# A seventh buffer for the experts' gate and up weights, and another order of the modulation products in attention

### What does this kernel compute?

```python
def adaln_terms(c, w_ada, b_ada):
    mod = jax.nn.silu(c) @ w_ada + b_ada
    return [m[:, None, :] for m in jnp.split(mod, 6, axis=-1)]
...
    xp = xp + mp[2] * merge_branches(attn_p, gm_p, ga, gb, w_proj_attn[l], w_proj_gmlp[l], w_out[l])
...
    hid = jax.nn.silu(jnp.einsum('td,edf->tef', t, w_gate[sl])) * jnp.einsum('td,edf->tef', t, w_up[sl])
    hid = hid * gate[:, sl, None].astype(hid.dtype)
    out = out + jnp.einsum('tef,efd->td', hid, w_down[sl])
...
    xp = xp + mp[5] * hierarchical_moe(modulate(xp, norm_ffn_g[l], mp[3], mp[4]), w_router_group[l], ...)
```

### What does the change do?

- `x2` of the four prompt tiles is stored to the output `y_p` during the routing, after each tile of `t2_rows` is stored. Its place in the arena (`at(0, GU)`) becomes a seventh buffer for gate and up weights. The tiles are read back into that place when position 27, the last to use the buffer, is done with it; the last block's residual products wait for them.
- The buffers of gate and up are numbered anew, so that the first loads take them in another order; down keeps six buffers.
- In attention the second half of a modulation product stands after the transposes of the first or second tile of probabilities, not after all of them. In groups with an odd number the first half stands before the gate block and not behind it.

```diff
@@ -94,7 +94,8 @@
 N_ITEMS = -(-2 * TOK // SB)
 SKIP = 8192.0
 
-BUFFERS = 6
+GU_BUFFERS = 7
+DN_BUFFERS = 6
 X_BUFFERS = 4
 
 
@@ -471,8 +472,8 @@
 
         GU, DN = KD * 2 * DE, 2 * D
         w_gu = [w.rearrange("p (k n) -> p k n", k=KD) for w in (
-            ring[:, 0, 0:GU], at(7168, GU), ring[:, 2, 0:GU], ring[:, 1, 0:GU],
-            hT.rearrange("p k n -> p (k n)")[:, 0:GU], at(21504, GU))]
+            ring[:, 0, 0:GU], at(7168, GU), hT.rearrange("p k n -> p (k n)")[:, 0:GU], at(21504, GU),
+            ring[:, 1, 0:GU], ring[:, 2, 0:GU], at(0, GU))]
         w_dn = [at(o, DN).rearrange("p (f n) -> p f n", f=2) for o in (11264, 13312, 15360, 17408, 5120, 25600)]
         x_rows = at(27648, X_BUFFERS * 512).rearrange("p (b n) -> p b n", b=X_BUFFERS)
         y_rows = at(29696, 1024).rearrange("p (b n) -> p b n", b=2)
@@ -494,8 +495,10 @@
         bank_full = [sem(f"bank_full{b}") for b in range(8)]
         bank_free = [sem(f"bank_free{b}") for b in range(8)]
         banks = Banks(bank_full, bank_free)
-        ring_full = [sem(f"ring_full{i}") for i in range(RING + 1)]
-        const_in = sem("const_in")
+        ring_full = [sem(name) for name in ("ring_full0_then_gu_got6", "ring_full1_then_x2_back0",
+                                          "ring_full2_then_x2_back1", "ring_full3_then_x2_back2")]
+        const_in = sem("const_then_x2_kept_then_x2_back3")
+        x2_kept = (const_in, 16 + 16 * NT)
         c_in = sem("c_in_then_s_kept")
         s_kept = (c_in, 16 + 32)
         const2_in = sem("const2_then_s_picked_in")
@@ -545,8 +548,14 @@
         over_counted, over_codes, over_hot_ready = sem("over_counted"), sem("over_codes"), sem("over_hot_ready")
         over_summed, over_rows_ready, over_turned, over_ready = (
             sem("over_summed"), sem("over_rows_ready"), sem("over_turned"), sem("over_ready"))
-        gu_got = [sem(f"gu_got{k}") for k in range(BUFFERS)]
-        dn_got = [sem(f"dn_got{k}") for k in range(BUFFERS)]
+        gu_got = [*(sem(f"gu_got{k}") for k in range(GU_BUFFERS - 1)), ring_full[0]]
+
+        def gu_loaded(pos):
+
+            k = pos % GU_BUFFERS
+            return gu_got[k], 16 * (pos // GU_BUFFERS + 1 + (SLOTS.count(0) if k == GU_BUFFERS - 1 else 0))
+
+        dn_got = [sem(f"dn_got{k}") for k in range(DN_BUFFERS)]
         x_got = [*(sem(f"x_got{i}") for i in range(X_BUFFERS - 1)), ki_in[2]]
 
         def rows_got(b):
@@ -604,6 +613,10 @@
         def sample_columns(rows):
 
             return rows.rearrange("b (q n) -> (b q) n", q=16)
+
+        def x2_back(t):
+
+            return (const_in, x2_kept[1] + 16) if t == NT - 1 else (ring_full[t + 1], 16 * (SLOTS.count(t + 1) + 1))
 
         def lone_wait(engine, semaphore, value, passed):
 
@@ -1012,7 +1025,8 @@
                     for a in range(4):
                         mm = pe.transpose(psum[:, b, a * P:(a + 1) * P], soft[g % 2][:, a, c * P:(c + 1) * P], ident)
                     banks.filled(mm, ("probsT", g, c))
-                ada_half(4 + g, 6 + (qb + 1) % 2, 1)
+                    if c == min(qb, 1):
+                        ada_half(4 + g, 6 + (qb + 1) % 2, 1)
                 if jp == 0:
                     banks.begin(pe, ("att", qb), 6 + qb % 2)
                 for c in range(qb + 1):
@@ -1032,8 +1046,11 @@
             mixing_products()
             gate_block(0)
             for g in range(N_GROUPS):
-                gate_block(g + 1)
+                if g % 2 == 0:
+                    gate_block(g + 1)
                 ada_half(4 + g, 6 + (g // 2 + 1) % 2, 0)
+                if g % 2:
+                    gate_block(g + 1)
                 if g + 1 < N_GROUPS:
                     att_scores(g + 1)
                 att_values(g)
@@ -1330,13 +1347,13 @@
                 if b < N_SCATTERED:
                     pos, _, first, _ = BLOCKS[b]
                     if first:
-                        pe.wait_ge(gu_got[pos % BUFFERS], 16 * (pos // BUFFERS + 1))
+                        pe.wait_ge(*gu_loaded(pos))
                     pe.wait_ge(xT_out, b + 1)
                     if b >= 2:
                         pe.wait_ge(hidden_done, b - 1)
                     if b == 3:
                         over_items()
-                    gate_up(p, w_gu[pos % BUFFERS], gu_full)
+                    gate_up(p, w_gu[pos % GU_BUFFERS], gu_full)
                     if b == 0:
                         gate_items()
                         over_code()
@@ -1356,13 +1373,13 @@
                 if b >= 1:
                     pos, _, first, _ = BLOCKS[b - 1]
                     if first:
-                        pe.wait_ge(dn_got[pos % BUFFERS], 16 * (pos // BUFFERS + 1))
+                        pe.wait_ge(dn_got[pos % DN_BUFFERS], 16 * (pos // DN_BUFFERS + 1))
                     pe.wait_ge(hT_out, b)
                     if b == 2:
                         banks.wait_drained(pe, "gate_items")
                     if b >= 3:
                         pe.wait_ge(y_out, b - 2)
-                    down(1 - p, w_dn[pos % BUFFERS], y_full)
+                    down(1 - p, w_dn[pos % DN_BUFFERS], y_full)
 
             def pe_pair(at):
                 for name in (("last", 0), ("last", 1), ("last", 2), ("last", NT - 1, 0), ("last", NT - 1, 1)):
@@ -1372,7 +1389,7 @@
                     x_transposes(j, j, over_xT)
                     pe.wait_ge(over_xT_out, at(2, j + 1))
                     pe.wait_ge(over_w[j], at(32, 32))
-                    gate_up(j, w_gu[2 + j], over_gu)
+                    gate_up(j, w_gu[j], over_gu)
                     lone_wait(pe, over_hidden, at(2, j + 1), over_passed)
                     hidden_transposes(j, over_hT)
                     pe.wait_ge(over_hT_out, at(2, j + 1))
@@ -1381,6 +1398,8 @@
 
             def last_residual(t, h):
 
+                if h == 0:
+                    pe.wait_ge(*x2_back(t))
                 if h == 0 or t == NT - 1:
                     name = ("last", t, h) if t == NT - 1 else ("last", t)
                     banks.begin(pe, name, *((LAST_BANK[t] + h,) if t == NT - 1 else (LAST_BANK[t], LAST_BANK[t] + 1)))
@@ -1395,8 +1414,8 @@
                 last_rows(t, 0)
                 banks.filled(last_rows(t, 1), ("last", t))
 
-            b, k = N_SCATTERED, LAST_POS % BUFFERS
-            pe.wait_ge(gu_got[k], 16 * (LAST_POS // BUFFERS + 1))
+            b, k, k_dn = N_SCATTERED, LAST_POS % GU_BUFFERS, LAST_POS % DN_BUFFERS
+            pe.wait_ge(*gu_loaded(LAST_POS))
             pe.wait_ge(xT_out, b + 1)
             pe.wait_ge(hidden_done, b - 1)
             gate_up(LAST_P, w_gu[k], gu_full)
@@ -1408,10 +1427,10 @@
             last_residual(0, 1)
             pe.wait_ge(over_ready, 1)
             n_steps = over_steps(pe)
-            pe.wait_ge(dn_got[k], 16 * (LAST_POS // BUFFERS + 1))
+            pe.wait_ge(dn_got[k_dn], 16 * (LAST_POS // DN_BUFFERS + 1))
             pe.wait_ge(hT_out, b + 1)
             pe.wait_ge(y_out, b - 1)
-            down(LAST_P, w_dn[k], y_full)
+            down(LAST_P, w_dn[k_dn], y_full)
             last_residual(1, 0)
 
 
@@ -1512,36 +1531,42 @@
             for k in range(4):
                 load_down(k, k, dn_got[k])
             banks.wait_full(sp, last_use["O0"])
-            load_gate_up(2, 2, gu_got[2])
+            load_gate_up(5, 5, gu_got[5])
             sp.wait_ge(t2_ready, 2)
             load_down(4, 4, dn_got[4])
             load_down(5, 5, dn_got[5])
             banks.wait_full(sp, last_use["O1"])
-            load_gate_up(3, 3, gu_got[3])
+            load_gate_up(4, 4, gu_got[4])
             sp.wait_ge(t2_stored[0], 16 * 3)
-            load_gate_up(4, 4, gu_got[4])
+            load_gate_up(2, 2, gu_got[2])
             sp.wait_ge(items_ready, 1)
             sp.wait_ge(exp_ready2, T5)
             banks.wait_full(sp, ("adaP", 11))
             sp.wait_ge(x_got[0], 16)
             banks.wait_drained(sp, "order")
             banks.wait_full(sp, "gate_sums")
-            load_gate_up(5, 5, gu_got[5])
+            load_gate_up(3, 3, gu_got[3])
             def next_down(pos, expert):
-                sp.wait_ge(y_full, LAST_BLOCK[pos - BUFFERS] + 1)
-                load_down(pos % BUFFERS, expert, dn_got[pos % BUFFERS])
+                sp.wait_ge(y_full, LAST_BLOCK[pos - DN_BUFFERS] + 1)
+                load_down(pos % DN_BUFFERS, expert, dn_got[pos % DN_BUFFERS])
 
             for pos in range(FIRST, NE):
-                k = pos % BUFFERS
+                k = pos % GU_BUFFERS
                 expert = sp.value_load(order[0:1, RANK_AT[pos]:RANK_AT[pos] + 1], min_val=FIRST, max_val=NE - 1)
                 if pos == LAST_POS:
                     next_down(pos - 1, previous)
-                sp.wait_ge(gu_full, LAST_BLOCK[pos - BUFFERS] + 1)
+                if pos < GU_BUFFERS:
+                    sp.wait_ge(*x2_kept)
+                else:
+                    sp.wait_ge(gu_full, LAST_BLOCK[pos - GU_BUFFERS] + 1)
                 load_gate_up(k, expert, gu_got[k])
```

(7 more changed lines are left out.)

### What does the profiler show before the change?

One profiled execution on the slowest core, in us unless ns is written; L12 is line 12 of the kernel. 1 busy time (PEld: TensorE's weight loads), 2 busy tenths in 40 slices (PEclk: granted clock), 3 DMA queues, 4 the chain that ended last, 5 costly groups with the idle time before them and its releaser, 6 DMA issues.

```text
span 770.9 us, 11131 instructions
## 1 busy us (share of the span) xinstructions
PE 742.4 (96%) x4235; PEld 466.1 (60%) x4235; DVE 409.2 (53%) x942; ACT 205.8 (27%) x418; POOL 170.1 (22%) x193
## 2 busy tenths in 40 slices
PE   7999999999999999997999999989999999999986
PEld 6445465688756657885888444657555555555542
DVE  4124399999999999610254235973433222222225
ACT  5012253305567685002000011221111111111112
POOL 2031011140000000074400004553233333333210
PEclk9999999999999999999999999988999999999999
DMA  8972064023256365453232842367999999999988
GB/s 346 411 250 97 0 213 159 22 106 114 99 207 239 111 227 192 151 196 133 79 118 84 344 178 96 139 260 268 408 423 422 428 424 423 429 423 421 426 342 328
DMA packets 29386, 187.72 MB, mean 244 GB/s; under 512 B 7265, under 2 KB 8353, under 8 KB 17937
## 3 DMA queue, kind: packets, MB, share of 16 engines
q1 hardware_dynamic: 18880, 164.98, 53.7%
q0 software_dynamic: 9536, 19.72, 7.6%
q10 hardware_dynamic: 912, 2.26, 0.8%
HBM read 180.89 MB, written 16.13 MB: 256 GB/s over the span
## 4 chain that ended last, share of the span: by engine, by line
PE 78%; DVE 9%; DMA 8%; issue 3%; ACT 1%; SPq 1%; POOL 1%; DVEq 0%; POOLq 0%; ACTq 0%
PE psum L810 23%; PE psum L1301 14%; PE psum L777 12%; PE psum L1315 7%; DMA arena<-in_experts 5%; PE psum L724 3%; PE psum L1294 2%; PE psum L670 2%; DMA ring<-in_stream 2%; DVE arena L2283 1%; DVE arena L2281 1%; DVE arena L2282 1%; PE psum L653 1%; PE psum L1308 1%; PE psum L908 1%
## 5 line engine op out<-in xcount | busy, mean ns | idle before, releaser
L810 PE MATMUL psum<-hT,ring 128*128 128x260 f32 x640 | 145.3, 387 | 5.9 <-issue 3.9
L810 PEld LDWEIGHTS psum<-hT,ring 128*128 128x128 f32 x640 | 121.5, 191 | 29.1 <-issue 8.7
L1784 ACT ACTIVATE arena<-psum 128x512 f32<-128x512 f32 (+10 forms) x127 | 68.2, 573 | 236.0 <-PE psum L810 50.1
L777 PE MATMUL psum<-ring,hT 128*128 128x512 f32 (+1 forms) x256 | 93.1, 517 | 0.0
L777 PEld LDWEIGHTS psum<-ring,hT 128*128 128x128 f32 x256 | 47.4, 190 | 41.8 <-issue 32.6
L1301 PE MATMUL psum<-ring,arena 128*64 128x256 f32 x608 | 69.0, 379 | 2.2 <-DMA ring<-in_experts 1.4
L1315 PE MATMUL psum<-arena 128*64 128x512 f32 x280 | 67.8, 605 | 1.4 <-issue 1.4
L1716 POOL DMA_INDIRECT expert_rows<-arena,router x34 | 34.4, 1012 | 141.5 <-DVE arena L2783 129.2
L1301 PEld LDWEIGHTS psum<-ring,arena 128*64 128x64 f32 x608 | 43.8, 137 | 31.3 <-issue 10.1
L2776 DVE COPY arena<-psum 128x128 f32<-128x128 f32 x35 | 10.2, 291 | 97.0 <-PE psum L1308 79.3
L810 PE MATMUL psum<-arena,ring 128*128 128x260 f32 x256 | 58.9, 386 | 0.0
(11 more groups left out here) (398 smaller groups left out, 965.5 us busy)
## 6 DMA issues: line engine op xcount, KB each, us to landing
ring<-in_stream SPq DMA_DIRECT2D x21, 2048.0 KB, 8.8
ring<-in_experts SPq DMA_DIRECT2D x16, 2048.0 KB
arena<-in_experts SPq DMA_DIRECT2D x32, 1024.0 KB
arena<-in_experts SPq DMA_DIRECT2D x11, 2048.0 KB
hT<-in_experts SPq DMA_DIRECT2D x5, 2048.0 KB
ring<-expert_rows SPq DMA_DIRECT2D x8, 512.0 KB, 7.1
ring<-in_stream SPq DMA_DIRECT2D x2, 1280.0 KB, 6.3
arena<-in_x_prompt SPq DMA_DIRECT2D x4, 512.0 KB, 6.2
```

Source lines behind the costliest of these rows:

```text
L777: mm = pe.matmul(psum[:, b, 0:width], hT[:, k, t * P:(t + 1) * P], w[:, k, :], start=(k == 0), stop=(k == KD - 1))
L810: mm = pe.matmul(psum[:, b0 + s, 0:HALF], w[:, k, f * P:(f + 1) * P], rhs[:, k, s * HALF:(s + 1) * HALF], start=(first and k == 0), stop=( ...
L1784: ins = act.activation(out, in_, func, scale=scale)
```

### What were the times without the change?

| what | value |
|---|---|
| time, median of three runs | 771.03 us (770.06 to 771.95) |
| the profiled execution: its time, its span | 772.66 us, 770.9 us |
| busy: PE, VectorE, ScalarE, GpSimd | 742.4, 409.2, 205.8, 170.1 us |
| mean DMA rate over the span; in the slices from 540 to 733 us | 244 GB/s; 408 to 429 GB/s |
| DMA busy share, in tenths, in the slices of 19.3 us that begin at 482, 501, 520 and 540 us | 3, 6, 7, 9 |
| chain that ended last: PE, VectorE, DMA | 78%, 9%, 8% |
| gate and up loads issued around the start of the experts (the first block's products begin at 527.14) | 524.10, 531.01, 538.88 us |
| sum of PE's waits for weights of experts | 2.0 us |

### What was expected?

TensorE was taken to bound the kernel, busy 742.4 of 770.9 us. The terms -2.4 - 1.2 + 0.5 + 3.7 gave +0.6 us, no change that can be told from zero: 771.6 us, range 768.2 to 774.4.

### Did it help?

New time over old: 1.0344, so slower.

The kernel with the change takes 796.72 us (median of 9 runs, 793.66 to 801.75) against 771.09 us of the kernel before (10 runs): a ratio of 1.0344, 95% interval 1.0318 to 1.0370. It is slower by some 26 us, far outside the forecast range.

A forecast was written before the change was run, and what follows sets the result against it.

The forecast's parts named there:

- The step that failed first: Attention, early first halves: priced by their weights' landing, +0.5 us in group 3 and +3.7 us in group 7.
- two early halves: Attention, groups 3 and 7: strongest other way, their weights found landed, ending near 767.5 us; chance of faster 0.22.
- The second step that failed: Attention: `ada11` load, before from about 288 to 294.6 us, starts some 1.4 us earlier and lands near 293.
- 1.8 and 3.7: Attention: TensorE waits from 230.78 till about 232.6 in group 3, mostly hidden (+0.5 us); group 7 costs +3.7 us.
- the 1.2 of the forecast: Attention, groups 4 to 7: second half between transposes hides a 0.31 us wait in each, -1.2 us.
- The buffer's gain of 2.4 us: Experts, near the end: TensorE's waits of 1.42 and 0.58 us and some tenths should go, about -2.4 us.
- one load of 2 MB, 5 us, ahead: Experts' weight stream: position 6 loads behind the 524.10 us load, not at 531.01, putting the stream roughly 5 us ahead.
- The read-back of the residual rows into the buffer: Behind the last weights: 2 MB takes back most of the lead, but is needed only after the last gate and up products.

### Why was the prediction wrong?

**The main cause: the first halves of the modulation products that moved ahead of the gate block in groups 1, 3, 5 and 7 wait for a bank of PSUM that ScalarE has not yet evicted, and for weights that have not yet landed, and behind each such wait TensorE's granted clock was low for some 6 us; together that is the loss of 26 us.** With the new order in attention alone the kernel took 797.56 us, a ratio of 1.0336 to the kernel before, as much as the whole change. In the trace of the changed kernel the stretch of attention takes 126.99 us where it took 98.88, 28.1 us longer, and its parts are counted:

| part of the stretch of attention, changed kernel less kernel before | us |
|---|---|
| waits for the bank in groups 1, 3 and 5: 3.01 + 3.55 + 4.06 | +10.6 |
| wait for the weights of `ada11` in group 7: 6.37 | +6.4 |
| waits of the scores for ScalarE's evictions: 0.79 + 0.78 + 0.78 + 1.13 | +3.5 |
| PE busy longer on the same products | +11.0 |
| idle time there before (VectorE's scores in groups 2 to 4, the transposes in 4 to 7) | -3.3 |
| sum | +28.1 (rounded) |

**The step that failed first: the early half was taken to need only its weights.** The prediction asked of the moved half when its weights land, and priced groups 3 and 7 by that; it spoke of two early halves, where the change moves four. Of groups 1 and 5, whose weights had long landed, it asked nothing. It did not ask when the output bank is free. The modulation products of groups 0 and 1 share a bank, as do those of 2 and 3 and so on, and ScalarE evicts the first behind the next group's exponentials: in group 1 a table load of 1.28 us and four activations, with the eviction ending at 208.51 while TensorE stood ready at 205.65. The gate block of 7.28 us that stood in between had hidden this. With ScalarE's eviction moved ahead of the exponentials, the whole change took 788.67 us; in the trace of the fastest of these runs (783.84 us) the waits in groups 1 and 5 fell from 3.01 and 4.06 to 0.29 us and none, and the slow products behind them were gone. In group 3 the wait stayed at 3.50 us with another name, the weights; bank and weights had come free within 0.3 us of each other, so of the 10.6 us in the table the 3.55 of group 3 belong to both. With the early half then kept only in groups 1 and 5, the kernel took 774.85 us, against 773.99 for the seventh buffer without any new order.

**The second step that failed: the load's time.** The prediction did see that `ada7` in group 3 and `ada11` in group 7 would come late, with TensorE waiting for them, but read their loads of 2 MB as 6.6 to 6.9 us, from the issue to where the rate falls in the view of the DMA's slices. That view still has 33 GB/s in the slice that ends at 295.5 us, and the trace before has this load of `ada11` landing at 296.34, 8.3 us after its issue at 288.00. The page of the profile before has 8.8 us as the median of these 21 loads from issue to landing, the last number of its line:

```profile
ring<-in_stream SPq DMA_DIRECT2D x21, 2048.0 KB, 8.8
```

With 8.3 to 8.8 us the forecast's own sums give waits of 3.2 to 3.7 us in group 3 (arrival at 230.78, load from 225.7) and 5.5 to 6.0 in group 7 (arrival at 289.4, load from 286.6), where it had 1.8 and 3.7. With the bank wait out of the way 3.50 and 5.43 us were measured, and in the changed kernel itself 6.37 in group 7. There the load was issued at 305.66 us; the rate was down to 33 GB/s from 312.5 on, but single transfers of 16 KB went on until 314.46, the load landed at 314.82 and the half started at 314.87. The Trainium skill, on the page "DMA: Bandwidth & Descriptors", section "Latency and other measured facts", speaks of a fixed cost of about 2 us in a DMA that the receipt dominates. This trace does not show a receipt of that length: only 0.4 us lie between the last bytes and the half.

**What was left out: the clock.** The prediction priced an idle microsecond of TensorE at one microsecond. After waits of 3.0 to 6.4 us the granted clock was 0.50 to 0.53 for the next 6 us, where it was 1.00 in the whole stretch before, and the same eight products took 1.94 us for 1.07, the gate block up to 9.41 for 7.28. That is 11.0 us of the 28.1. The Trainium skill, on the page "TensorE: Matmul & The Clock Gate", section "Part 1: The HAM clock gate", gives two levels, 1.2 GHz when cold and 2.4 GHz when warm. A granted clock of 0.50 is the lower and 1.00 the higher, and the trace agrees.

**Also left out: what a gate block between half and scores did.** With the half ahead of the gate block, the scores follow that block directly and wait 0.8 us for ScalarE to evict it, in groups 1, 3 and 5.

**Where the mechanism was right.** The second half between the transposes does hide TensorE's four waits of 0.31 us for ScalarE in groups 4 to 7. With that move alone the kernel took 770.08 us, ratio 0.9975 (0.9949 to 1.0001), so a gain is not shown; from group 1's gate block to gate block 9 it was 0.6 us shorter, not the 1.2 of the forecast, with a wait of 1.13 us before the scores made in group 6 in return.

**The buffer's gain of 2.4 us was mis-sized, and its price was not seen.** It was already more than the 2.0 us that all of TensorE's waits for weights of experts came to in the trace before. That the seventh buffer puts the stream of weights one load of 2 MB, 5 us, ahead supposed that the DMA stood idle for as long as the next load was waiting for a buffer. It was busy with the loads already queued: between the first expert products and 545 us the seventh buffer moved only 0.47 MB more, an estimated 1.1 us' worth, and the waits for weights near the end fell from 2.2 us (0.41, 1.22 and 0.59 with six buffers, in the run with only the second halves moved) to 1.8 us (1.33 and 0.48 with the buffer alone). The way from the first expert products to the last gate and up products was 0.7 us shorter (217.52 us against 218.18). The read-back of the residual rows into the buffer, said to be harmless since the residual products need it late, did cost TensorE only 0.34 us. But its 2 MB move while the last scatter that the picked rows (the experts' results for each row of the final sum) wait for is under way, and VectorE then waited 3.30 us for them. The buffer alone took 773.99 us, ratio 1.0029 (1.0001 to 1.0056); without the read-back, which leaves the residual rows out of the sum, it took 770.90 us, ratio 0.9977 (0.9952 to 1.0001), and VectorE waited 0.54 us. So of the change's two parts one brings nothing and the other costs 26 us. That the changed kernel's trace reaches block 3 of the experts 3.4 us sooner from the same load on is no gain of the buffer: in the trace before the granted clock was 0.93 there; with six buffers and a granted clock of 1.00, in the run with only the second halves moved, the way from block 0 to block 3 took 20.91 us (524.52 to 545.43), with seven 20.88 (523.55 to 544.43).

**Left open.** With the early eviction the four runs spread from 783.84 to 792.84 us and the slower ones have lower mean clocks; only the fastest has a trace, so it isn't known which stretch slowed the others.

### What carries over to other kernels?

An instruction that moves forward meets every wait that its old neighbour used to cover: list all it needs (its inputs' landing, its output bank's eviction, and what the evicting engine has queued before that), each with the time it was ready in the old trace, before pricing the move. Price a load by its time to landing, not by its bytes or by where its rate falls, and a wait on TensorE by the wait plus the slow products behind it. Another buffer helps only by the transfers that the DMA really leaves undone, and spilling data to make room for it puts traffic where the data comes back.

### What did the runs show of the hardware?

- Waits of 3.01, 3.55, 4.06 and 6.37 us were each followed by a granted clock of 0.50 to 0.53 over the next 5.8 to 6.1 us; waits of 0.8 to 1.1 us in the same stretch were not followed by slow products. With ScalarE's early eviction, a wait of 3.50 us was followed by a half at full speed (1.07 us) and a slow gate block (8.97 us): the slow time does not always begin with the first product.
- A 2 MB load of the stream took 8.3 us from issue to landing before the change (288.00 to 296.34) and 9.2 after it (305.66 to 314.82). Its end straggles: fifteen of its sixteen parts had landed by 295.47 and by 313.29 us, 0.9 and 1.5 us before the last.
- The scatter of block 33 and the way to the loads of the picked rows took 2.3 us without other traffic behind the weights (743.68 to 745.99, from the scatter's start to those loads' issue, with six buffers) and 6.1 us with the read-back in flight (742.16 to 748.23).
